# SSD phase of a hybrid encoder on one Trainium2 core: the low parts of the weights by an adding transfer, low products last, bias transfers spread

## The chip, the cores and the metric

One core of a Trainium2 chip runs the whole program in one launch. The time is microseconds of device time for that launch; lower is better. The kernel is written by hand against the engines: every engine has its own instruction list, and semaphores order them.

## What is computed

A two-layer encoder runs over two request groups (256 and 512 tokens, width 1024). Both layers also attend to 256 memory tokens per group. What matters here is layer 0, whose mixer is a bidirectional Mamba-2 scan (SSD):

```python
proj = h @ w_in                                   # 1024 -> z, x, B, C, dt, q_mem
xbc = silu(depthwise_conv_centred(xbc, conv_w, conv_b))
y_fwd = ssd_direction(xs, bm, cm, dt_f, dt_bias_f, a_log_f)
y_bwd = flip(ssd_direction(flip(xs), flip(bm), flip(cm), flip(dt_b), ...))
y = rmsnorm((y_fwd + y_bwd + d_skip[:, None] * xs) * silu(z), norm_g)
x = x + rmsnorm(concat([y, m]) @ w_out[i], post_g[i])
```

Layer 1 is a neighbourhood attention with a table of relative biases, `na_rpb`, for each of its 32 heads.

## The kernel before

**Products in split precision.** A matrix product with weights is done as three: a weight tile is split into a high part `Wh` (the weight rounded to the matrix engine's 32-bit format) and a low part `Wl` (weight minus high part); activations have a high and a low part too (`Hh`, `Hl`; `Mh`, `Ml`). TensorE adds high x high, high x low and low x high into one bank.

**Units.** Weights come in units of 512 KB (128 partitions x 1024 values). There are two slots of raw weights (`Wraw`) and two of parts (`Wh`, `Wl`), so unit k uses slot k mod 2. A dense unit (`pe_dense`, line 200) multiplies eight 128x128 blocks with the 256 prompt tokens (first span) and then with the 512 sample tokens (second span), 24 matmuls each. An output unit (`pe_out_tiles`, line 251) makes six tiles of 128 tokens x 512 columns with 6 matmuls each. Output units come in pairs.

**Who hands on what.** SyncE (SP) issues all loads in one order written by hand. `load_unit` (line 161) waits until unit k-2 has been split (semaphore `w_ready`), then loads unit k. GpSimd (POOL) runs `split_unit` (line 180): it waits until the raw unit has landed and until TensorE has finished unit k-2 (`unit_done`), rounds `Wraw` into `Wh` (line 188), waits for that, subtracts `Wh` from `Wraw` into `Wl` (line 191), and raises `w_ready`. TensorE waits for `w_ready` before the first matmul of a unit. So the split of unit k can run while TensorE works on unit k-1.

**The SSD phase** (`ssd_phase`, line 1448) runs over 16 pairs of heads, n = 0 to 15. In one step TensorE does the dense unit of x for the next pair (between its two spans it transposes this pair's x, line 1921), the states (line 1951), one dense unit of z, for some n one more dense unit for B or C, at even n from 2 to 12 a pair of output units, and then the output of the scan (lines 1980 and 1984). VectorE does the convolution taps (line 1329), scaling (line 1768), segments (lines 1785 and 1788), the products with C (line 1803), the decay products (lines 1745 and 1814), the carried states (line 1821), the low parts of the mixed output (line 1735) and the additions of output tiles (lines 296 and 298). ScalarE does evictions, exponentials and SiLU. In all the phase has 53 units: 37 dense and 16 output units.

**SP's order in one step** is: the x weights of step n+2's pair, weights for B or C, the z weights, output weights, then `load_ab` (a 1.5 MB broadcast of decay sums, which waits for ScalarE and VectorE). At n = 1 it also issues 15 transfers, and at n = 2 seven more, which spread the bias table in DRAM (`rp_dram` to `gs_dram` and `gp_dram`) for layer 1; layer 1 reads them over 350 us later.

Of the kernel before, what the change touches and what calls it, by code (L numbers as in the profile page):

```python
# [14 lines left out]
P = 128  # L15
D = 1024
KC = D // P
# [6 lines left out]
HEADS = 32  # L24
# [56 lines left out]
def encoder_kernel(nc, x_prompt, x_sample, mem_prompt, mem_sample, pre_g, post_g, mem_g, w_mem_kv, w_out,  # L81
# [3 lines left out]
    with ctx:  # L85
# [58 lines left out]
        passed, constants = sem("passed"), sem("constants")  # L144
        dve_c, act_c, pool_c = sem("dve_c"), sem("act_c"), sem("pool_c")
# [15 lines left out]
        def load_unit(sp, src, dims):  # L161
            s = U["sp"].k % 2
            dst = Wraw[:, s, :].rearrange("p (k c) -> p k c", k=dims)

            sp.wait_ge(w_ready, U["sp"].value + 1)
            settle(sp)
            sp.dma_start(dst, src).then_inc(raw_landed[s], 16)
            U["sp"].next()
# [25 lines left out]

        def settle(eng):

            eng.sem_inc(passed, 1)


        def pe_dense(pe, spans=SPAN, units=1, H=None, between=None):  # L200
# [8 lines left out]
            for t0, t1 in spans:  # L209

                pe.wait_ge(dense_free, h.value + 1)
                for k in range(KC):
                    for i, (w, x) in enumerate(((wh, hh), (wh, hl), (wl, hh))):
                        mm = pe.matmul(DB[h.k % 2][:, 0:t1 - t0], w[:, k, :], x[:, k, t0:t1],  # L214
                                       start=(k == 0 and i == 0), stop=(k == KC - 1 and i == 2))
# [35 lines left out]
        def pe_out_tiles(pe, tiles, mix=MIXED):  # L251
# [7 lines left out]
            for i in tiles:  # L259

                pe.wait_ge(out_added, o.value + 1)
                for k in range(2):
                    for j, (x, w) in enumerate(((hi, wh), (lo, wh), (hi, wl))):
                        mm = pe.matmul(A[4 + o.k % 2][:, :], x[k][:, i * P:(i + 1) * P], w[:, k, :],  # L264
                                       start=(k == 0 and j == 0), stop=(k == 1 and j == 2))
# [1182 lines left out]
        def ssd_phase(phase, pre, nxt, mixes):  # L1448
# [74 lines left out]
            unit0, half0, mix0 = pre.units - 4, pre.half - 8, MX["pe"].k + 4  # L1523

# [9 lines left out]
            def sync(sp):  # L1534
# [7 lines left out]
                for n in range(PAIRS):  # L1542
# [13 lines left out]
                    if n == 1:  # L1556
                        sp.wait_ge(padded, 32)
                        for rr in range(15):
                            src = bass.AP(rp_dram.tensor, (14 - rr) * 80 + 31, [[1200, HEADS], [-1, 16], [1, 32]])
                            sp.dma_start(gs_dram[:, :, rr, :], src).then_inc(expanded, 16)  # L1560
                    if n == 2:
                        for rr in range(7):
                            src = bass.AP(rp_dram.tensor, (10 - rr) * 80 + 31, [[1200, HEADS], [-1, 32], [1, 48]])
                            sp.dma_start(gp_dram[:, :, rr, :], src).then_inc(expanded, 16)
# [12 lines left out]
            def gpsimd(pool):  # L1577
                chain(pool, "pool")
                for _ in range(unit_index(PAIRS) - 4 + 2):
                    split_unit(pool)  # L1580
# [960 lines left out]
```

## Time and profile before

| | |
|---|---|
| median of three runs | 2144.1 us (2144.02 to 2144.78) |
| span of the profiled execution, first to last instruction | 2143.2 us |
| TensorE busy | 2099.4 us, 98% |
| VectorE busy | 1089.1 us, 51% (in the SSD phase 530 of 605 us) |
| GpSimd busy | 924.6 us, 43% |
| mean granted TensorE clock | 0.997 |

No time of its own is recorded for the profiled execution beside its span; the span stands 0.9 us under the median of the runs. Starts are counted from the start of the span. A line with square brackets shows how long the engine was idle before that instruction, and what released it. In groups of instructions, busy time is followed by the mean duration of one in ns. Consecutive matmuls overlap, so the rate of TensorE is read from the distance between starts and not from a matmul's own duration.

### The profile page before, as it was taken

The numbers are of one execution on the slowest core, as the hardware profiler recorded it, in microseconds if no ns is written. First come the engines' busy times: TensorE is split into PE (matmuls) and PEld (weight loads), VectorE is DVE, ScalarE is ACT, GpSimd is POOL, SyncE is SP. The second block draws the span as 40 slices with busy tenths as digits, with TensorE's granted clock in tenths as the row PEclk, the third lists the DMA queues.
The fourth block names the chain that finished last, engine by engine and source line by source line (L and its number), as shares of the span: only waits on it lengthen the run. The fifth ranks groups of instructions, "written<-read, shape, count | busy, mean of one in ns | idle before, by whom it ended". The sixth has DMA issues, their size and how long they took to land.

```text
span 2143.2 us, 31195 instructions
## 1 busy us (share of the span) xinstructions
PE 2099.4 (98%) x12580; PEld 1789.7 (84%) x12580; DVE 1089.1 (51%) x1866; ACT 800.1 (37%) x1943; POOL 924.6 (43%) x623
## 2 busy tenths in 40 slices
PE   8999999999999999999999999999999999999997
PEld 7888887788898888787788887888888888888885
DVE  4104332598898898897712233144333423541447
ACT  4123122465464555473322111143424323432343
POOL 5533332333343343325742332654454445544544
PEclk9999999999999999999999999999999999999999
DMA  5221112335232233235331111322131223123213
GB/s 189 90 68 53 51 50 74 137 98 143 80 109 80 70 118 100 78 119 173 125 125 50 50 50 50 96 87 68 59 88 59 68 59 96 40 68 86 69 50 118
DMA packets 206685, 184.19 MB, mean 86 GB/s; under 512 B 23916, under 2 KB 172684, under 8 KB 206541
## 3 DMA queue, kind: packets, MB, share of 16 engines
q1 hardware_dynamic: 206541, 182.20, 27.7%
q8 instruction: 100, 1.64, 0.3%
q14 instruction: 44, 0.36, 0.1%
HBM read 168.19 MB, written 12.21 MB: 84 GB/s over the span
## 4 chain that ended last, share of the span: by engine, by line
PE 50%; DVE 4%; issue 1%; ACT 0%; DMA 0%; POOL 0%; DVEq 0%; POOLq 0%; ACTq 0%
PE bank L214 25%; PE bank L264 9%; PE bank L574 6%; PE bank L2411 2%; PE bank L2439 2%; PE bank L1067 2%; PE bank L2422 2%; PE bank L1093 1%; DVE acc L944 1%; PE bank L1131 1%; DVE acc L940 1%; DMA R<-macc_dram 0%; PE bank L447 0%; DVE R L422 0%; PE bank L2483 0%
## 5 line engine op out<-in xcount | busy, mean ns | idle before, releaser
L188 POOL TENSOR_SCALAR Wh<-Wraw 128x1024 fp32r<-128x1024 f32 x217 | 245.9, 1133 | 1100.2 <-issue 755.2
L214 PE MATMUL bank<-Hh,Wh 128*128 128x512 f32 (+1 forms) x1936 | 664.6, 343 | 3.2 <-ACT R L817 1.4
L214 PE MATMUL bank<-Hl,Wh 128*128 128x512 f32 (+1 forms) x1936 | 652.0, 337 | 0.0
L214 PE MATMUL bank<-Hh,Wl 128*128 128x512 f32 (+1 forms) x1936 | 651.0, 336 | 0.0
L191 POOL TENSOR_TENSOR Wl<-Wraw,Wh 128x1024 fp32r<-128x1024 f32 x217 | 550.6, 2537 | 18.1
L214 PEld LDWEIGHTS bank<-Hh,Wh 128*128 128x128 f32 x1936 | 367.7, 190 | 51.0 <-issue 10.8
L214 PEld LDWEIGHTS bank<-Hh,Wl 128*128 128x128 f32 x1936 | 367.3, 190 | 39.0
L214 PEld LDWEIGHTS bank<-Hl,Wh 128*128 128x128 f32 x1936 | 367.9, 190 | 36.6 <-issue 1.7
L298 DVE TENSOR_TENSOR acc<-bank,acc 128x512 f32<-128x512 f32 x240 | 165.0, 690 | 166.3 <-PE bank L264 165.5
L264 PE MATMUL bank<-Wh,Mh 128*128 128x512 f32 x528 | 208.7, 395 | 8.7 <-DVE acc L298 7.6
L264 PE MATMUL bank<-Wh,Ml 128*128 128x512 f32 x528 | 205.7, 390 | 0.0
L264 PE MATMUL bank<-Wl,Mh 128*128 128x512 f32 x528 | 205.7, 390 | 0.0
L2161 POOL TENSOR_TENSOR R<-R 128x160 f32<-128x160 f32 (+2 forms) x160 | 108.8, 720 | 83.9 <-DVE R L2329 83.8
L1329 DVE SCALAR_TENSOR_TENSOR R<-R 128x770 f32<-128x770 f32 x96 | 125.9, 1312 | 13.6 <-ACT R L1268 11.8
L264 PEld LDWEIGHTS bank<-Wh,Mh 128*128 128x128 f32 x528 | 99.1, 188 | 36.8 <-DVE acc L298 14.2
L2293 DVE TENSOR_SCALAR R<-R 128x256 f32<-128x256 f32 (+2 forms) x192 | 126.3, 723 | 1.1
L960 DVE TENSOR_REDUCE R<-bank 128x2 f32<-128x512 f32 x24 | 16.6, 692 | 214.9 <-PE bank L1093 214.9
L2302 DVE TENSOR_TENSOR R<-bank,R 128x256 f32<-128x256 f32 (+1 forms) x32 | 24.2, 836 | 199.1 <-PE bank L2439 199.1
L2323 DVE CUSTOM_DVE_ANT_0 R<-bank,R 128x160 f32<-128x160 f32 (+2 forms) x192 | 57.9, 364 | 125.1 <-PE bank L2411 124.8
L246 ACT ACTIVATE R<-bank 128x512 f32<-128x512 f32 x62 | 37.2, 599 | 224.3 <-PE bank L214 224.3
L264 PEld LDWEIGHTS bank<-Wl,Mh 128*128 128x128 f32 x528 | 99.1, 188 | 21.0
L264 PEld LDWEIGHTS bank<-Wh,Ml 128*128 128x128 f32 x528 | 99.1, 188 | 19.6
(259 smaller groups left out, 3124.0 us busy)
## 6 DMA issues: line engine op xcount, KB each, us to landing
Wraw<-in_na_w_in_dram SPq DMA_DIRECT2D x80, 512.0 KB, 3.8
Wraw<-in_ssd_w_in_dram SPq DMA_DIRECT2D x57, 512.0 KB, 4.2
Wraw<-in_w_out_dram SPq DMA_DIRECT2D x48, 512.0 KB, 3.3
R<-acs_dram SPq DMA_DIRECT2D x16, 1536.0 KB, 6.8
Wraw<-in_w_mem_kv_dram SPq DMA_DIRECT2D x32, 512.0 KB, 3.9
R<-gs_dram SPq DMA_DIRECT2D x32, 128.0 KB, 3.5
R<-R SPq DMA_DIRECT2D x32, 128.0 KB, 3.6
macc_dram<-acc SPq DMA_DIRECT2D x1, 3072.0 KB, 11.5
```

The source lines that it names most:

```text
L188: pool.tensor_scalar(Wh[:, s, :], Wraw[:, s, :], 1.0, 1.0, ALU.mult, ALU.mult).then_inc(pool_c, 1)
L191: pool.tensor_tensor(Wl[:, s, :], Wraw[:, s, :], Wh[:, s, :].bitcast(F32), ALU.subtract)\
L214: mm = pe.matmul(DB[h.k % 2][:, 0:t1 - t0], w[:, k, :], x[:, k, t0:t1], start=(k == 0 and i == 0), stop=(k == KC - 1 and i == 2))
L264: mm = pe.matmul(A[4 + o.k % 2][:, :], x[k][:, i * P:(i + 1) * P], w[:, k, :], start=(k == 0 and j == 0), stop=(k == 1 and j == 2))
L298: dve.tensor_tensor(dst, A[4 + o.k % 2][:, :], dst, ALU.add).then_inc(out_added, 1)
L574: mm = pe.matmul(self.banks[t][:, :], x[:, 2 * j + k, tok], y[:, k, :], start=(j == 0 and k == 0 and p == 0), stop=(j == 3 and k == 1 and ...
L1067: mm = pe.matmul(V_BANK[t][:, :], x[:, 2 * j + k, tok], y[:, k, :], start=(j == 0 and k == 0 and p == 0), stop=(j == 3 and k == 1 and p == 2))
L1329: i = dve.scalar_tensor_tensor(o, x[:, k:k + w], self.cw[:, m + 24 * k:m + 24 * k + 1], o, ALU.mult, ALU.add)
L2161: i = pool.tensor_tensor(o, m, src, ALU.add)
L2293: i = dve.tensor_scalar(s, s, rinv[:, o, h:h + 1], None, ALU.mult)
L2323: i = dve.tensor_tensor_reduce(Sb[:, h, S_AT[b]:S_AT[b] + w], A[3 * h + bk][:, c0:c0 + w], Bm[:, h, m:m + w], 1.0, -3e38, ALU.add, ALU.max ...
L2411: mm = pe.matmul(A[3 * h + bk][:, c0:c0 + w], qF[f, q0:q0 + P], kF[f, k0:k0 + w], start=True, stop=True)
```

## The change

In the SSD phase alone, for its 53 units, GpSimd does the split in another way (`split_unit_by_dma`). It first writes the negated rounded weight into `Wl`, then issues a transfer that adds `Wraw` to `Wl` within SBUF, then rounds `Wraw` into `Wh` and raises `w_ready`. The transfer raises a new semaphore, `low_landed`. Before it starts a unit, GpSimd also waits until the transfer of the unit before has landed. SP waits for the transfer of unit k-2 before it loads unit k, since the transfer reads the raw slot. In these units TensorE does, in every span and every output tile, all products with `Wh` first and those with `Wl` last, and waits for `low_landed` ahead of the first of them.

The 22 bias transfers move in SP's order: two of the first 15 at each step n = 1 to 8 (one at n = 8), and one of the other seven at each step n = 9 to 15, each time behind `load_ab`.

```diff
@@ load_unit
             sp.wait_ge(w_ready, U["sp"].value + 1)
+            wait_low(sp, U["sp"].k - 2)
             settle(sp)
             sp.dma_start(dst, src).then_inc(raw_landed[s], 16)
@@ new functions
+        BY_DMA = {}
+
+        def low_count(unit):
+            first, last = BY_DMA["units"]
+            return unit - first + 1 if first <= unit < last else 0
+
+        def wait_low(eng, unit):
+            if low_count(unit):
+                eng.wait_ge(low_landed, 16 * low_count(unit))
+
+        def split_unit_by_dma(pool):
+            u = U["pool"]
+            s = u.k % 2
+            pool.wait_ge(raw_landed[s], u.base * 8 + 16 * (u.k // 2 + 1))
+            pool.wait_ge(unit_done, u.value + 1)
+            if low_count(u.k) > 1:
+                pool.wait_ge(low_landed, 16 * (low_count(u.k) - 1))
+            settle(pool)
+            CH["pool"].next()
+            pool.tensor_scalar(Wl[:, s, :], Wraw[:, s, :], -1.0, 1.0, ALU.mult, ALU.mult).then_inc(pool_c, 1)
+            pool.wait_ge(pool_c, CH["pool"].value)
+            pool.dma_start(Wl[:, s, :].bitcast(F32), Wraw[:, s, :], accum_op=ALU.add).then_inc(low_landed, 16)
+            pool.tensor_scalar(Wh[:, s, :], Wraw[:, s, :], 1.0, 1.0, ALU.mult, ALU.mult).then_inc(w_ready, 1)
+            u.next()
@@ pe_dense
-                for k in range(KC):
-                    for i, (w, x) in enumerate(((wh, hh), (wh, hl), (wl, hh))):
-                        mm = pe.matmul(DB[h.k % 2][:, 0:t1 - t0], w[:, k, :], x[:, k, t0:t1],
-                                       start=(k == 0 and i == 0), stop=(k == KC - 1 and i == 2))
+                by_dma = low_count(u.k)
+                terms = [(k, w, x) for k in range(KC) for w, x in ((wh, hh), (wh, hl), (wl, hh))]
+                if by_dma:
+                    terms.sort(key=lambda t: t[1] is wl)
+                for i, (k, w, x) in enumerate(terms):
+                    if by_dma and i == 2 * KC:
+                        wait_low(pe, u.k)
+                    mm = pe.matmul(DB[h.k % 2][:, 0:t1 - t0], w[:, k, :], x[:, k, t0:t1],
+                                   start=(i == 0), stop=(i == 3 * KC - 1))
@@ pe_out_tiles: the same with 6 terms, the wait ahead of the fifth (j == 4)
...
@@ ssd_phase
+            BY_DMA["units"] = pre.units, pre.units + unit_index(PAIRS) - 4 + 2
@@ ssd_phase, sync
                     if n == 1:
                         sp.wait_ge(padded, 32)
-                        for rr in range(15):
+                    if 1 <= n <= 8:
+                        for rr in range(2 * n - 2, min(2 * n, 15)):
                             src = bass.AP(rp_dram.tensor, (14 - rr) * 80 + 31, [[1200, HEADS], [-1, 16], [1, 32]])
                             sp.dma_start(gs_dram[:, :, rr, :], src).then_inc(expanded, 16)
-                    if n == 2:
-                        for rr in range(7):
-                            src = bass.AP(rp_dram.tensor, (10 - rr) * 80 + 31, [[1200, HEADS], [-1, 32], [1, 48]])
-                            sp.dma_start(gp_dram[:, :, rr, :], src).then_inc(expanded, 16)
+                    elif n >= 9:
+                        rr = n - 9
+                        src = bass.AP(rp_dram.tensor, (10 - rr) * 80 + 31, [[1200, HEADS], [-1, 32], [1, 48]])
+                        sp.dma_start(gp_dram[:, :, rr, :], src).then_inc(expanded, 16)
@@ ssd_phase, gpsimd
                 for _ in range(unit_index(PAIRS) - 4 + 2):
-                    split_unit(pool)
+                    split_unit_by_dma(pool)
```

## Rows read from the trace of the kernel before

**Rows 1.** Page, part 1: busy time, share of the span, instructions, by engine.
```profile
PE 2099.4 (98%) x12580; PEld 1789.7 (84%) x12580; DVE 1089.1 (51%) x1866; ACT 800.1 (37%) x1943; POOL 924.6 (43%) x623
```

**Rows 2.** Windows, SSD phase: stretch, length, busy by engine, granted clock, DMA share, GB/s.
```profile
405.00:1010.00 605.00, 591.49 (x3983) 514.69 (x3982) 530.10 (x749) 339.23 (x824) 229.03 (x113) 1.00 0.35 111
```

**Rows 3.** Timeline of TensorE, SSD phase: start, duration, instruction, idle before and its releaser.
```profile
440.50 0.44 PE L1980 MATMUL bank<-R 128*64 128x128 f32 x4 [1.69 <-DVE R L1821]
500.42 0.50 PE L264 MATMUL bank<-Wh,Mh 128*128 128x512 f32 x1 [0.93 <-DVE acc L296]
848.43 2.02 PE L1951 MATMUL bank<-R 128*128 128x128 f32 x16 [0.60 <-issue]
865.29 0.50 PE L264 MATMUL bank<-Wh,Mh 128*128 128x512 f32 x1 [2.43 <-DVE acc L298]
910.95 0.88 PE L1921 MATMUL bank<-ident,R 128*128 128x128 f32 x6 [1.40 <-ACT R L1277]
918.35 1.91 PE L1951 MATMUL bank<-R 128*128 128x128 f32 x15 [1.04 <-issue]
958.85 0.44 PE L1980 MATMUL bank<-R 128*64 128x128 f32 x4 [1.57 <-DVE R L1821]
974.51 0.47 PE L264 MATMUL bank<-Wh,S14h 128*128 128x512 f32 x1 [1.01 <-DVE acc L298]
```

**Rows 4.** Groups by line, GpSimd, 405 to 1010 us: busy us, mean ns, idle before.
```profile
L191 POOL TENSOR_TENSOR Wl<-Wraw,Wh 128x1024 fp32r<-128x1024 f32 x56 | 155.0, 2768 | 4.7
L188 POOL TENSOR_SCALAR Wh<-Wraw 128x1024 fp32r<-128x1024 f32 x57 | 74.8, 1311 | 373.7 <-issue 207.5 <-PE bank L214 68.1 <-DMA Wraw<-in_ssd_w_in_dram 60.3
```

**Rows 5.** Timeline of VectorE: the same instructions beside GpSimd work and without it.
```profile
421.28 5.54 DVE L1803 TENSOR_TENSOR R<-R 128x256 f32<-128x256 f32 x4
459.18 4.18 DVE L1329 SCALAR_TENSOR_TENSOR R<-R 128x770 f32<-128x770 f32 x4
830.86 7.50 DVE L1329 SCALAR_TENSOR_TENSOR R<-R 128x770 f32<-128x770 f32 x4
891.54 2.49 DVE L1803 TENSOR_TENSOR R<-R 128x256 f32<-128x256 f32 x4
900.63 9.11 DVE L1329 SCALAR_TENSOR_TENSOR R<-R 128x770 f32<-128x770 f32 x4
```

**Rows 6.** Timeline of GpSimd: three splits, with idle before and its releaser.
```profile
572.78 1.05 POOL L188 TENSOR_SCALAR Wh<-Wraw 128x1024 fp32r<-128x1024 f32 x1 [7.46 <-issue]
573.91 2.40 POOL L191 TENSOR_TENSOR Wl<-Wraw,Wh 128x1024 fp32r<-128x1024 f32 x1
...
831.70 1.09 POOL L188 TENSOR_SCALAR Wh<-Wraw 128x1024 fp32r<-128x1024 f32 x1 [18.41 <-DMA Wraw<-in_ssd_w_in_dram]
...
900.02 1.06 POOL L188 TENSOR_SCALAR Wh<-Wraw 128x1024 fp32r<-128x1024 f32 x1 [16.97 <-DMA Wraw<-in_ssd_w_in_dram]
```

**Rows 7.** Timeline of TensorE: a wait inside an output unit, and starts of two units.
```profile
573.56 0.39 PE L264 MATMUL bank<-Wl,Mh 128*128 128x512 f32 x1
573.79 0.39 PE L264 MATMUL bank<-Wh,Mh 128*128 128x512 f32 x1
...
580.77 0.39 PE L264 MATMUL bank<-Wh,Mh 128*128 128x512 f32 x1
...
838.58 0.39 PE L214 MATMUL bank<-Hh,Wh 128*128 128x256 f32 x1
...
839.04 0.28 PE L214 MATMUL bank<-Hh,Wh 128*128 128x256 f32 x1
839.15 0.28 PE L214 MATMUL bank<-Hl,Wh 128*128 128x256 f32 x1
```

**Rows 8.** Timeline of SP's queue: issue of seven `gp` transfers, of `load_ab` and of loads.
```profile
487.26 10.68 SPq L1564 DMA_DIRECT2D gp_dram<-rp_dram  x7
...
821.94 0.37 SPq L1217 DMA_DIRECT2D R<-acs_dram  x1
822.41 1.89 SPq L167 DMA_DIRECT2D Wraw<-in_ssd_w_in_dram  x2
```

**Rows 9.** DMA issues: count, KB each, median us from issue to landing.
```profile
Wraw<-in_ssd_w_in_dram SPq DMA_DIRECT2D x57, 512.0 KB, 4.2
R<-acs_dram SPq DMA_DIRECT2D x16, 1536.0 KB, 6.8
...
gp_dram<-rp_dram SPq DMA_DIRECT2D x7, 192.0 KB, 4.9
```

More of the change, by code:

```diff
@@ L144, in encoder_kernel @@
         passed, constants = sem("passed"), sem("constants")
+        low_landed = sem("low_landed")
         dve_c, act_c, pool_c = sem("dve_c"), sem("act_c"), sem("pool_c")
@@ L261, in pe_out_tiles @@
                 pe.wait_ge(out_added, o.value + 1)
[L262 to L265, printed above, removed]
+                by_dma = low_count(u.k)
+                terms = [(k, x, w) for k in range(2) for x, w in ((hi, wh), (lo, wh), (hi, wl))]
+                if by_dma:
+                    terms.sort(key=lambda t: t[2] is wl)
+                for j, (k, x, w) in enumerate(terms):
+                    if by_dma and j == 4:
+                        wait_low(pe, u.k)
+                    mm = pe.matmul(A[4 + o.k % 2][:, :], x[k][:, i * P:(i + 1) * P], w[:, k, :],
+                                   start=(j == 0), stop=(j == 5))
                 o.next()
```

## The prediction

> **What bounds the kernel now.** I read the page's busy line first: TensorE is busy 98% of the span [rows 1]. A change can therefore win only what TensorE idles, unless it takes matmuls away, and this one takes none. The windows confine it to the SSD phase: 605 us, TensorE busy 591.5, granted clock 1.00 (the 2.4 GHz level), so no clock is to be won either; VectorE is busy 530 us there, far more than in the rest [rows 1, 2]. Third, the timeline of TensorE in that phase, for its idle gaps: eight carry 10.7 us [rows 3]. Six name VectorE or an evident VectorE successor: "ACT L1277" at 910.95 is the SiLU behind the convolution taps of line 1329, and the two "issue" gaps stand before line 1951, whose operands come from line 1768 on VectorE. None of the eight waits for a split on GpSimd. So GpSimd is not late today; the question is what it does to VectorE.
>
> The timeline of VectorE answers that. Four instructions of line 1803 take 2.49 us at 891.54 but 5.54 at 421.28, where two GpSimd splits fall near; four taps of line 1329 take 4.18 us at 459.18 but 7.50 at 830.86 and 9.11 at 900.63, where two splits run back to back [rows 5, 6]. VectorE loses 3.05, 3.3 and 4.9 us in these three places. GpSimd's own work stretches as well: the subtraction takes 2.40 us alone and 2.77 in the mean of the phase, the rounding 1.05 and 1.31 [rows 4, 6]. The two engines hold each other up, and VectorE loses about what GpSimd needs for reading: 3.45 us a split (1.05 + 2.40) [rows 6].
>
> **Change 1, GpSimd's work.** The subtraction (2.40 us) goes, a second one-input pass (1.05 us) comes: 3.45 becomes 2.10 us a split, down 39%. What VectorE loses should fall by as much: 3.05 to 1.9, 3.3 to 2.0, 4.9 to 3.0. The issue of the transfer on GpSimd is shown by no row. The nearest are SP's: 1.53 us for one `gp` transfer (10.68/7) and 0.37 for `load_ab` [rows 8]; I take 1.0, so `w_ready` comes after about 1.13 + 1.0 + 1.13 = 3.3 us against 1.13 + 2.40 = 3.5 now, no difference. This is not below nothing, since it is an instruction that wasn't there.
>
> What it wins is on the path. Each gap in rows 3 closes if the VectorE chain ahead of it gets its length back. 440.50 (1.69): line 1803 alone lost 3.05 a little before, and 39% of that is 1.2, with a second stretched stage in the same chain; it mostly closes. 848.43 and 865.29 (0.60 + 2.43): VectorE lost 3.3 in the taps and met two more splits; closes mostly. 910.95 and 918.35 (1.40 + 1.04): 4.9 lost just before, back 1.9, and more because the second split must now wait for the first's transfer and moves away from the taps. 500.42 (0.93) and 974.51 (1.01) have VectorE as releaser too. 958.85 (1.57) stays: it follows a step in which VectorE begins only when TensorE is done. So 10.67 - 1.57 = 9.1 us can be won; I take 8.0. From below: if the issue holds VectorE up as the subtraction did, it is 0; from above 9.1.
>
> **Change 2, the low products' wait.** Nothing else stands on TensorE's queue but the matmuls behind it, so a late transfer stops TensorE, and everything after it waits. Satisfied waits cost nothing that can be seen: the first matmul of a tile stands behind a wait, and starts 0.23 us after its predecessor like any other [rows 7]. There are 2 x 37 + 6 x 16 = 170 of them.
>
> How late may the transfer be? Tightest in steady work is the second output unit of a pair (six of them): GpSimd starts at 572.78 and could issue at 573.91; TensorE starts the unit at 580.77 and needs `Wl` after four matmuls of 0.23, at 581.7. That leaves 7.8 us from issue to landing [rows 6, 7]. Other units have GpSimd a whole unit further ahead. How long does it take? No row has an adding transfer. It reads two times 512 KB and writes one. From below, a load of 512 KB lands after 4.2 us; from above, one of 1536 KB after 6.8 [rows 9], plus an issue of up to 1.5 [rows 8], 8.3. I take 5.5, nearer the lower row, since the bytes written are 512 KB. So in steady work the wait is covered by 2.3 us. The Trainium skill, page "DMA: Bandwidth & Descriptors", section "Anatomy of one DMA", gives for a GpSimd-issued transfer some 2.0 us plus bytes/436 GB/s; for 512 KB that is 3.2 us, an estimate by that page, and by it the late places of change 4 would vanish and the time be 2136.1. No run here shows it yet.
>
> **Change 3, SP's wait for the transfer.** Behind it on SP's queue stand all loads, `load_ab` and the bias transfers. A raw slot comes free at about 1.1 + 5.5 = 6.6 us after the split's start, not 3.5. Raw data is used a unit later than that and lands 4.2 us after issue [rows 9]; where GpSimd idles 7.46 us for TensorE and not for data, as before the split at 572.78 [rows 6], 3.1 us later is covered. Cost 0; without the cover, up to 3.1 at a step.
>
> **Change 4, bias transfers.** The bursts at n = 1 and 2 (the second holds SP 10.7 us) go; no gap in rows 3 hangs on them: won 0. What is added: one `gp` transfer behind `load_ab` in steps 9 to 15. Twice the next weights are late already: GpSimd waits 18.41 and 16.97 us for data at 831.70 and 900.02 [rows 6]. There SP issues 1.5 us later and the data queues behind 192 KB (4.9 us to landing alone, some of it in parallel): I take 2.7 us later. The split then starts at 834.4, the transfer goes out at 835.5 and lands at 841.0; TensorE began the unit at 838.58 and needs `Wl` after 16 matmuls of 0.12 (two neighbours start at 839.04 and 839.15), at 840.5 [rows 7]. Late by 0.5 us, and by about the same or more at 906. From below 0 (data no later), from above 4.2 each (landing after 8.3 with 2.7 late is 843.8, and `Wh` late too). I take 1.0 each, 2.0 in all.
>
> **Sum.** 2143.2 - 8.0 + 2.0 = 2137.2 us of span; the median of the runs is 0.9 above the profiled span: **2138.1 us**.
>
> **Rivals.**
> A. *No relief.* The issue on GpSimd, or the adding itself, holds VectorE up as long as the subtraction did; the gaps stay and the two late places come on top: 2144.1 + 0 to 2 = 2145. For it: GpSimd still makes two passes. Against: VectorE's losses go with reading time in every row.
> B. *The transfer is too slow* (slower than before). The point is 7.8 us. At 9 us six output units wait 1.2 (7) and the two late places 4 each (8): -8 + 7 + 8, 2151. Above about 10 us it is a rate: one split per 605/53 = 11.4 us is needed, and with each split waiting for the previous transfer, 12 + 1.1 us x 53 = 694 against 605, 2225. For it: three streams of 512 KB at once, beside 111 GB/s of other traffic. Against: 1536 KB land in 6.8.
> C. *VectorE holds up the making of the transfer's descriptors.* GpSimd's rounding stretches from 1.05 to 1.31 in the mean beside VectorE; if the issue, too, must wait for a VectorE operation, it comes up to one group later, 2.5 us by line 1803 [rows 5]: 5.5 + 2.5 = 8.0, 0.2 late in six units, 2.5 more at the two late places: 2138.1 + 1 + 5 = 2144. The Trainium skill, "SBUF — State Buffer", section "SBUF: two separate sides", has such a rule: while VectorE runs an operation that uses two ports, GpSimd cannot write descriptors, and it says a GpSimd-issued transfer then appears blocked. The stretched rows agree that the engines exclude each other; whether descriptors are hit no row shows.
> D. *The change does not do what it says*: `Wl` lands before `Wh` is ready and the order of products is idle; the time is then the forecast's without the late places, 2136.
>
> **How the numbers follow.** The forecast with D, 2134 to 2139.8: 52%. A and C, 2139.8 to 2148.4: 24%. B from 2148.4 to 2154: 10%; B beyond: 12%; better than 2134: 2%. The range 2134 to 2154 leaves out 14%. A measurement tells about 0.2% (4.3 us) from no change, so faster means under 2139.8 and slower over 2148.4: 0.54, 0.24, 0.22.
>
> **What would show it.** In the profile after: line 1803 and 1329 shorter beside splits; the gaps at lines 1980, 1951, 1921 and 264 gone but for the one near 958; the transfers landing under 7.8 us; new idle of TensorE before matmuls with `Wl` only in steps 12 and 14. Idle before `Wl` in every output pair shows B; unchanged VectorE durations show A; a GpSimd issue of 2 us or more shows C.

## The result and the profile after

The changed kernel takes 2132.56 us (2132.35 to 2134.68, five runs) beside 2144.1 for the kernel before on the same chip: a ratio of 0.9944, 95% interval [0.9932, 0.9956]. Run again beside the last experiments it gave 2133.92 and 0.9949 [0.9936, 0.9961]. It is faster, as forecast, but the time lies 5.5 us under the forecast of 2138.1 and 1.4 us under the lower end of the range, 2134; the second run lies 0.1 us under it, so the range was missed narrowly.

The page of after, part 1, and the windows of the SSD phase (stretch, length, busy by engine, granted clock, DMA share, GB/s), which answer [rows 1, 2]:

```profile
PE 2097.0 (98%) x12580; PEld 1790.2 (84%) x12580; DVE 1058.4 (50%) x1866; ACT 799.7 (37%) x1943; POOL 880.5 (41%) x676
...
405.00:1000.00 595.00, 589.56 (x3985) 515.50 (x3984) 498.44 (x749) 340.61 (x827) 187.57 (x166) 1.00 0.62 159
```

GpSimd is busy 41 us less and VectorE 32 us less (in a stretch 10 us shorter, as the phase is), although VectorE's program has not changed; the DMA share rises from 0.35 to 0.62. TensorE's waits from 400 to 1000 us of after (who, waited for whom: total us, times, longest):

```profile
PE bank L301 <- DVE acc L335: 2.0, 4, 0.7
PE bank L2019 <- DVE R L1860: 1.6, 1, 1.6
PE bank L1941 <- DVE acc L335: 1.0, 1, 1.0
PE bank L246 <- ACT R L277: 0.7, 1, 0.7
```

In before the same view adds up to 13.2 us. Of the gaps of [rows 3] the 1.57 at line 1980 is left (line 2019 now) and 0.60 of the one at 974.51; the other six are gone. No wait for `Wl` stands in the list; two small ones that it does not print come below. Line numbers of after: 1329 is 1366, 1803 is 1842, 1735 is 1774, 264 is 301, 214 is 246, 298 is 335.

**How the phase is measured.** TensorE runs 12580 matmuls in all these kernels. So I compare the start of the matmul at the same place of TensorE's program in two traces. From the one that starts at 398.05 us in before to the one at 1009.91 the kernel before needs 611.86 us, the changed kernel 601.37: the phase wins 10.5 us (11.0 in the second trace). By place:

| place in before, us | won there, us | gap of [rows 3], us |
|---|---|---|
| 440.50 | 1.7 | 1.69 |
| 500.42 | 1.1 | 0.93 |
| 848.43 | 0.8 | 0.60 |
| 865.29 | 2.7 | 2.43 |
| 910.95, 918.35 | 2.9 | 1.40 + 1.04 |
| 974.51 | 0.5 | 1.01 |
| all output units, about 0.15 each for most | about 1.2 | none shown |
| small gains and losses elsewhere, net | -0.4 | |

The seven gaps gave about 9.6 us. Outside the phase after stands 1.8 us ahead before it begins (0.3 won at the start of the program, 1.5 near 270) and loses 1.6 us behind it; the 1.5 and the 1.6 are TensorE's clock. Windows of before, then of after, the column ahead of the last two being the granted clock:

```profile
268.00:272.00 4.00, 4.00 (x32) 3.35 (x28) 0.98 (x3) 1.24 (x3) 0.00 (x0) 0.50 0.38 127
...
2094.00:2098.00 4.00, 3.67 (x16) 2.89 (x17) 3.69 (x11) 0.35 (x1) 0.00 (x0) 1.00 0.36 131
```

```profile
268.00:272.00 4.00, 4.00 (x34) 3.48 (x31) 1.09 (x3) 1.24 (x3) 0.00 (x0) 0.75 0.34 123
...
2082.00:2086.00 4.00, 3.93 (x10) 3.11 (x11) 2.91 (x10) 0.09 (x1) 0.00 (x0) 0.57 0.40 131
```

At 268 us before ran at the 1.2 GHz level for the whole window and after for half of it. Behind the same idle of 1.9 us (2094.33 in before, 2082.07 in after) after fell to that level and before did not. These differences change from one execution to the next (the second trace of the changed kernel, "after_again" below, shows 1.00 at 268 where the first shows 0.75), so I put them down to no part of the change, and compare kernels by the length of the phase.

### The profile page after: what moved, and what is told of

Read it like the earlier page. It is cut to its first block, busy times and chain, and to the rows that moved or that the text cites. A ratio compares the mean times of both kernels' runs of the same rounds, so it can differ in the third digit from the quotient of the medians.

```text
span 2132.7 us, 31300 instructions
## 1 busy us (share of the span) xinstructions
PE 2097.0 (98%) x12580; PEld 1790.2 (84%) x12580; DVE 1058.4 (50%) x1866; ACT 799.7 (37%) x1943; POOL 880.5 (41%) x676
## 4 chain that ended last, share of the span: by engine, by line
PE 50%; DVE 3%; issue 1%; ACT 0%; DMA 0%; POOL 0%; DVEq 0%; POOLq 0%; ACTq 0%
PE bank L246 25%; PE bank L301 9%; PE bank L611 6%; PE bank L2450 2%; PE bank L2478 2%; PE bank L1104 2%; PE bank L2461 2%; PE bank L1130 1%; DVE acc L981 1%; PE bank L1168 1%; DVE acc L977 1%; DVE acc L971 0%; PE bank L484 0%; PE bank L2522 0%; PE bank L1163 0%
## 5 line engine op out<-in xcount | busy, mean ns | idle before, releaser
L246 PE MATMUL bank<-Hh,Wh 128*128 128x512 f32 (+1 forms) x1936 | 653.0, 343 | 3.2 <-ACT R L854 1.4
L246 PE MATMUL bank<-Hl,Wh 128*128 128x512 f32 (+1 forms) x1936 | 640.7, 337 | 0.0
L246 PE MATMUL bank<-Hh,Wl 128*128 128x512 f32 (+1 forms) x1936 | 566.3, 336 | 0.0
L190 POOL TENSOR_SCALAR Wh<-Wraw 128x1024 fp32r<-128x1024 f32 x164 | 175.7, 1071 | 742.5 <-issue 553.6
L193 POOL TENSOR_TENSOR Wl<-Wraw,Wh 128x1024 fp32r<-128x1024 f32 x164 | 403.7, 2462 | 13.7
L246 PEld LDWEIGHTS bank<-Hh,Wl 128*128 128x128 f32 x1936 | 348.4, 190 | 38.6 <-DMA Wl<-Wraw 0.2
L216 POOL TENSOR_SCALAR Wl<-Wraw 128x1024 fp32r<-128x1024 f32 x53 | 67.7, 1277 | 379.6 <-PE bank L246 153.6
L301 PE MATMUL bank<-Wl,Mh 128*128 128x512 f32 x528 | 192.8, 391 | 0.0
L1366 DVE SCALAR_TENSOR_TENSOR R<-R 128x770 f32<-128x770 f32 x96 | 117.7, 1226 | 16.8 <-ACT R L1305 14.9
```

Of the source, the lines that this page charges most:

```text
L190: pool.tensor_scalar(Wh[:, s, :], Wraw[:, s, :], 1.0, 1.0, ALU.mult, ALU.mult).then_inc(pool_c, 1)
L193: pool.tensor_tensor(Wl[:, s, :], Wraw[:, s, :], Wh[:, s, :].bitcast(F32), ALU.subtract)\
L216: pool.tensor_scalar(Wl[:, s, :], Wraw[:, s, :], -1.0, 1.0, ALU.mult, ALU.mult).then_inc(pool_c, 1)
L1366: i = dve.scalar_tensor_tensor(o, x[:, k:k + w], self.cw[:, m + 24 * k:m + 24 * k + 1], o, ALU.mult, ALU.add)
```

## What became of VectorE and GpSimd

VectorE in after at the places of [rows 5]: the product with C that took 5.54 us at 421.28, and the taps of 830.86 (7.50) and 900.63 (9.11).

```profile
419.44 2.49 DVE L1842 TENSOR_TENSOR R<-R 128x256 f32<-128x256 f32 x4
...
825.80 6.05 DVE L1366 SCALAR_TENSOR_TENSOR R<-R 128x770 f32<-128x770 f32 x4
...
891.88 6.06 DVE L1366 SCALAR_TENSOR_TENSOR R<-R 128x770 f32<-128x770 f32 x4
```

GpSimd in after: a split with nothing beside it, and the two late places, with idle before and its releaser:

```profile
568.37 1.05 POOL L216 TENSOR_SCALAR Wl<-Wraw 128x1024 fp32r<-128x1024 f32 x1 [7.70 <-PE bank L246]
569.72 0.87 POOL L218 DMA_DIRECT2D Wl<-Wraw  x1 [0.30 <-POOL Wl L216]
570.32 1.35 POOL L219 TENSOR_SCALAR Wh<-Wraw 128x1024 fp32r<-128x1024 f32 x1
...
827.02 1.76 POOL L216 TENSOR_SCALAR Wl<-Wraw 128x1024 fp32r<-128x1024 f32 x1 [18.96 <-DMA Wraw<-in_ssd_w_in_dram]
829.08 0.86 POOL L218 DMA_DIRECT2D Wl<-Wraw  x1 [0.30 <-POOL Wl L216]
...
892.56 1.25 POOL L216 TENSOR_SCALAR Wl<-Wraw 128x1024 fp32r<-128x1024 f32 x1 [18.44 <-DMA Wraw<-in_ssd_w_in_dram]
894.11 0.86 POOL L218 DMA_DIRECT2D Wl<-Wraw  x1 [0.30 <-POOL Wl L216]
894.71 1.35 POOL L219 TENSOR_SCALAR Wh<-Wraw 128x1024 fp32r<-128x1024 f32 x1
898.88 1.04 POOL L216 TENSOR_SCALAR Wl<-Wraw 128x1024 fp32r<-128x1024 f32 x1 [2.82 <-DMA Wl<-Wraw]
```

The split is ready after 3.30 us (568.37 to 571.67). Of the taps' four instructions (4.18 us without company [rows 5]) 1.9 us are lost in each of the two places, instead of 3.3 and 4.9. At 898.88 the second split waits for the first one's transfer and falls behind the taps, where in before both fell into them.

**A figure for the hold-up.** For each line and shape of VectorE I take the median of its instructions beside which GpSimd does nothing, and sum what those beside GpSimd's passes took above it. The instructions are the same in all kernels, by their place in VectorE's program: those that run from 405 to 1000 us in before. Before: 75.9 us; after: 43.2, which is 43% less (39% was forecast). The expectations below were written with an earlier count of this figure, which gave about 80 for before, 48 for after, 34 for transfer_behind and 88 for wh_two_inputs, where this one gives 75.9, 43.2, 29.8 and 95.7. Beside the issue of a transfer alone there is no excess: 0.0 us in sum over 21 instructions in after.

**The transfer.** Group of its 53 instructions in after (min, median, max, the last line of the same view from 405 to 1000 us):

```profile
L218 POOL DMA_DIRECT2D Wl<-Wraw x53: 865/878/1022, 398.6 to 958.4; - x53
...
DMA to landing us min/median/max: 4.5/4.6/11.6
```

The median hides a second group: 13 transfers take 7.4 to 11.6 us. The slowest goes out 0.6 us behind a store of 3072 KB at 406.31, the other twelve 0.4 to 3.5 us behind `load_ab`, for instance the one issued at 844.40, which lands 9.5 us later, behind SP's issue at 843.28, and the one at 908.90 (10.2 us) behind 908.54:

```profile
843.28 0.37 SPq L1254 DMA_DIRECT2D R<-acs_dram  x1
843.70 0.53 SPq L1603 DMA_DIRECT2D gp_dram<-rp_dram  x1
...
908.54 0.37 SPq L1254 DMA_DIRECT2D R<-acs_dram  x1
908.96 0.53 SPq L1603 DMA_DIRECT2D gp_dram<-rp_dram  x1
```

TensorE's first matmul with the low part there starts at 854.99 and 919.18:

```profile
854.99 0.39 PE L301 MATMUL bank<-Wl,Mh 128*128 128x512 f32 x1
...
919.18 0.50 PE L301 MATMUL bank<-Wl,Mh 128*128 128x512 f32 x1
```

The first landed 1.1 us in time. The second landed at 919.14, and the matmul starts 0.04 us behind that. The same 0.04 stands in the dense unit at 428 us, whose transfer lands at 430.56:

```profile
430.60 1.22 PE L246 MATMUL bank<-Hh,Wl 128*128 128x256 f32 x8
```

In both traces of the changed kernel these two starts stand 0.04 us behind the landing, and TensorE loses 0.1 to 0.3 us there against before: it did wait for the low part, by less than the list of waits prints. Worked out so for every unit, the time to spare is 2.5 to 2.9 us in six of the second output units of a pair, 0 to 2.1 in eight other output units (the first ones of pairs among them), 0 in the dense unit at 428 us, 1.1 to 5 in ten dense units, and 6 to 12.5 in the rest.

The Trainium skill, "DMA: Bandwidth & Descriptors", "Anatomy of one DMA", gives 2.0 us plus bytes/436 GB/s, by which 512 KB would be 3.2 us, an estimate; the shortest of the 53 took 4.5, so the measured time decides.

## The experiments

The theory after the first comparison (theory 1): VectorE is held up less because GpSimd reads less, and all else is worth nothing. The rivals: the new order and earlier hand-over win (1), or the spread bias transfers do (2).

| kernel | median, us | ratio to before, 95% interval | phase won, us | VectorE held up, us |
|---|---|---|---|---|
| before | | | 0 | 75.9 |
| after (second run) | 2133.9 | 0.9949 [0.9936, 0.9961] | 10.5 (11.0) | 43.2 (43.7) |
| bias_only | 2146.0 | 1.0007 [0.9998, 1.0017] | -1.9 | 76.8 |
| order_only | 2144.1 | 0.9996 [0.9986, 1.0005] | -1.8 | 76.0 |
| early_high | 2143.7 | 0.9997 [0.9988, 1.0007] | -1.2 | 76.9 |
| one_input | 2132.1 | 0.9939 [0.9925, 0.9954] | 12.9 | 31.6 |
| no_bias | 2140.4 | 0.9980 [0.9971, 0.9990] | 4.2 | 43.7 |
| wh_two_inputs | 2164.7 | 1.0097 [1.0082, 1.0112] | -19.5 | 95.7 |
| transfer_behind | 2133.7 | 0.9951 [0.9936, 0.9965] | 9.9 | 29.8 |
| low_not_last | 2136.2 | 0.9964 [0.9952, 0.9977] | 7.8 | 41.7 |
| gs_spread | 2133.6 | 0.9948 [0.9935, 0.9962] | 10.2 | 42.7 |
| mixed | 2134.7 | 0.9954 [0.9942, 0.9967] | 9.3 | 33.3 |
| two_inputs_behind | 2148.5 | 1.0020 [1.0011, 1.0029] | -4.4 | 64.1 |

Each ratio is to runs of before on the same occasion, whose median was 2145.4 us for the first four experiments, 2145.2 for the next four and 2144.1 for the last four; so kernels of different occasions are compared by ratio. The phase is from one trace each; the two traces of after differ by 0.5 us in it. A negative number is a longer phase than in before.

**bias_only**: the kernel before with the diff's part in SP's list alone.

> The kernel before with the bias transfers spread as in the changed kernel, nothing else. Theory 1 (the win is VectorE no longer held up by GpSimd's two-input subtraction): no gap of TensorE in rows 3 hangs on these transfers, so the time is that of before, 2144 within 1.5 us, and the gaps at 440 (1.69), 865 (2.43), 911 (1.40) and 918 (1.04) are still there. Rival 2 (the bursts cost time now and spreading them wins it): 2140 or less. The forecast's change 4 (one more transfer ahead of late weight loads costs 1.0 us in each of two places): 2146, though here the low part needs no transfer, so that it could only be read from weights that land later at about 832 and 900.

1.0007 [0.9998, 1.0017]: no gain, as theory 1 and not rival 2 has it. The gaps do not all stay: the taps near 865 and 911 come out better (3.5 us won in the two), and 4.6 us are lost at 932: 3.6 in a wait for VectorE, and most of the rest by TensorE's clock behind it (granted 0.58 from 931 to 935 us). There the weights land later behind a `gp` transfer, so that the two-input pass falls on a tap that an output tile's addition waits behind. What is won or lost by moving a split is again VectorE's time.

**order_only**:

```diff
+                terms.sort(key=lambda t: t[1] is wl)   # units of the phase, no transfer, no wait
```

> The kernel before with the products of the SSD phase in the new order (all with the high part first, those with the low part last in each span and tile); the split is that of before, with no transfer and no new wait, and the bias transfers stand as before. Theory 1: the order alone gives nothing to VectorE, the gaps of rows 3 stay, 2144 within 1 us; if the 0.1 to 0.2 us that the changed kernel wins in each of its 16 output units comes from the order, it is 1 to 2 us less, 2142.5. Rival 1 (the order of the products is what wins): 2133 to 2136.

The order wins nothing: 0.9996 [0.9986, 1.0005], VectorE held up 76.0 us as in before (75.9). The 0.15 us per output unit do not appear either, so they are not the order's. The phase is 1.8 us longer in this trace; 1.6 of that is TensorE's clock behind the gap of 2.4 us near 865, granted 0.52 from 863.5 to 867 us, where before has the same gap and 1.00 behind it.

**early_high** (against the kernel before; order and waits as in the changed kernel):

```diff
-            pool.tensor_scalar(Wh[:, s, :], Wraw[:, s, :], 1.0, 1.0, ALU.mult, ALU.mult).then_inc(pool_c, 1)
+            pool.tensor_scalar(Wh[:, s, :], Wraw[:, s, :], 1.0, 1.0, ALU.mult, ALU.mult).then_inc(w_ready, 1)
...
-            pool.tensor_tensor(Wl[...], Wraw[...], Wh[...].bitcast(F32), ALU.subtract).then_inc(w_ready, 1)
+            pool.tensor_tensor(Wl[...], Wraw[...], Wh[...].bitcast(F32), ALU.subtract).then_inc(low_landed, 16)
```

> No adding transfer: GpSimd rounds into Wh and raises w_ready at once, then subtracts into Wl as before and raises the second semaphore; order of products, waits for the low part and SP's wait as in the changed kernel, bias transfers as before. Theory 1 (GpSimd's two-input pass holds VectorE up): GpSimd reads as much as before, so the gaps stay: 2144 within 1.5 us, VectorE's taps of line 1329 keep a mean near 1.3 us. Rival 1 (high parts handed on earlier, low parts behind their own wait): w_ready comes 2.4 us earlier in each split; 2133 to 2136.

2143.7, as theory 1 has it; VectorE is held up 76.9 us. Handing the high part on 2.4 us earlier and waiting for the low part late is worth nothing as long as the subtraction stays on GpSimd. Rival 1 falls.

**one_input**:

```diff
-            pool.tensor_tensor(Wl[...], Wraw[...], Wh[...].bitcast(F32), ALU.subtract).then_inc(w_ready, 1)
+            pool.tensor_scalar(Wl[...], Wraw[...], 0.0, 1.0, ALU.mult, ALU.mult).then_inc(w_ready, 1)
```

> The kernel before with the subtraction in the SSD phase replaced by a one-input pass of the same size (Wl gets the raw weight times zero, so the low products of the weights are left out of the result); no transfer, no new wait, order and bias transfers as before. Theory 1: GpSimd reads 2.1 us a split as in the changed kernel and VectorE is relieved as much: 2133 to 2136, gaps at 440, 865, 911, 918 and 974 gone. Rivals 1 and 2 (order, early hand-over, or bias transfers win): 2144 less what the shorter split alone hands on earlier, 2143 to 2145.

2132.1: without transfer, wait, order or spread, the shorter pass alone gives the whole win and 2.4 us more of the phase than the change. Of the gaps of [rows 3] only the one of 1.57 at 958.85 is left. The taps take 1095 ns in the mean, 1299 in before and 1202 in after. Groups by line of VectorE in this kernel, then in after (busy us, mean ns | idle before):

```profile
L1341 DVE SCALAR_TENSOR_TENSOR R<-R 128x770 f32<-128x770 f32 x85 | 93.1, 1095 | 3.8 <-ACT R L1280 2.2
```

```profile
L1366 DVE SCALAR_TENSOR_TENSOR R<-R 128x770 f32<-128x770 f32 x85 | 102.2, 1202 | 4.9 <-ACT R L1305 3.2
```

**no_bias**: the changed kernel with SP's list as in before.

> The changed kernel with the bias transfers in their two bursts again (15 at n = 1, 7 at n = 2). Theory 1: the spread is worth nothing and costs nothing: the changed kernel's 2132.6 within 1.5 us. Forecast of change 4: 2.0 us less, 2130.6. Rival 2 (spreading wins): 2135 or more.

Theory 1 and the forecast missed, and rival 2's "2135 or more" came: 2140.4, a loss of 6.3 us in the phase against after, 3.3 of it at one matmul. Waits of TensorE in this kernel (four of its list), and SP's queue and GpSimd there:

```profile
PE bank L246 <- POOL Wh L219: 3.2, 1, 3.2
PE bank L301 <- DVE acc L335: 2.7, 3, 1.3
...
PE bank L246 <- DMA Wl<-Wraw: 0.4, 1, 0.4
PE bank L301 <- DMA Wl<-Wraw: 0.2, 1, 0.2
```

```profile
453.25 14.41 SPq L1598 DMA_DIRECT2D gs_dram<-rp_dram  x15
467.78 1.16 SPq L169 DMA_DIRECT2D Wraw<-in_ssd_w_in_dram  x2
...
472.95 1.05 POOL L216 TENSOR_SCALAR Wl<-Wraw 128x1024 fp32r<-128x1024 f32 x1 [19.29 <-DMA Wraw<-in_ssd_w_in_dram]
```

The z weights stand behind 15 transfers, and GpSimd gets them at 472.95 (463.67 in after, where two transfers stand ahead). In before it gets them at 471.81 and is ready at 475.96, when TensorE comes (476.01).

The shorter pass alone does not make the burst late: one_input has it, the same burst, and the gap at 440 won, and TensorE does not wait at this unit. It comes at 473.90, and GpSimd starts at 469.55. SP's queue and GpSimd in one_input:

```profile
452.49 12.20 SPq L1572 DMA_DIRECT2D gs_dram<-rp_dram  x15
...
469.55 1.26 POOL L201 TENSOR_SCALAR Wh<-Wraw 128x1024 fp32r<-128x1024 f32 x1 [15.47 <-DMA Wraw<-in_ssd_w_in_dram]
```

What no_bias has beside is the adding transfer. It goes out at 451.45, ahead of `load_ab`, which lands after 8.2 us instead of 6.0, and SP needs 14.41 us for the 15 issues instead of 12.20 (early_high, without a transfer: 6.5 and 12.72); the weights behind them come 3.4 us later than in one_input, while TensorE is 0.9 us further ahead. No run takes the transfer away here and leaves the rest, so this is read from the two traces. Of what else is lost up to 513 us, two waits for low parts cost about 1 us, and the rest is small waits for VectorE. This is the one interaction in the change: the spread is worth nothing alone (bias_only) and about 6 us together with the adding transfer.

**wh_two_inputs**:

```diff
-            pool.tensor_scalar(Wh[:, s, :], Wraw[:, s, :], 1.0, 1.0, ALU.mult, ALU.mult).then_inc(w_ready, 1)
+            pool.tensor_tensor(Wh[...], Wraw[...], one, ALU.mult).then_inc(w_ready, 1)   # one: the tile of ones
```

> The changed kernel with Wh made by a two-input pass on GpSimd (raw weight times a tile of ones, same result), so that GpSimd reads as long as before the change, with transfer, order, waits and bias transfers as changed. Theory 1: VectorE is held up as before and the gaps come back: 2140 to 2145. Rival 1 (transfer, order and early hand-over win): 2133 to 2135, the two-input pass costing only a hand-over 1.3 us later, which is hidden.

Right in direction, wrong in size: not back at before but 20 us behind it. VectorE is held up 20 us more than in before, though its two-input passes are no longer (2.72 us in the mean, 2.77 in before), and that goes to the path in full. Place accounts for it. TensorE's waits of this kernel, and VectorE and GpSimd beside an output unit:

```profile
PE bank L303 <- DVE acc L337: 17.8, 18, 2.1
```

```profile
577.00 2.69 POOL L220 TENSOR_TENSOR Wh<-Wraw,ones 128x1024 fp32r<-128x1024 f32 x1
...
586.49 2.69 POOL L220 TENSOR_TENSOR Wh<-Wraw,ones 128x1024 fp32r<-128x1024 f32 x1
```

```profile
578.19 2.33 DVE L1368 SCALAR_TENSOR_TENSOR R<-R 128x770 f32<-128x770 f32 x1
...
587.71 2.30 DVE L1368 SCALAR_TENSOR_TENSOR R<-R 128x770 f32<-128x770 f32 x1
```

Between an output unit's additions VectorE does a tap of 1.01 us. The two-input pass starts 2.0 us after the split's start, behind the issue, where it is 1.1 in before, and meets that tap: 2.3 us, and the next tile waits 1.0. In before the subtraction runs from 573.91 to 576.31 [rows 6] and has only 0.36 us left when the tap starts:

```profile
575.95 1.18 DVE L1329 SCALAR_TENSOR_TENSOR R<-R 128x770 f32<-128x770 f32 x1
```

1.18 against 1.01 us: 0.17 us, and in after, where no pass reaches it, this tap takes 1.01. That is where the 0.15 us per output unit come from.

**transfer_behind**:

```diff
-            pool.wait_ge(pool_c, CH["pool"].value)
-            pool.dma_start(Wl[...].bitcast(F32), Wraw[...], accum_op=ALU.add).then_inc(low_landed, 16)
             pool.tensor_scalar(Wh[:, s, :], Wraw[:, s, :], 1.0, 1.0, ALU.mult, ALU.mult).then_inc(w_ready, 1)
+            pool.wait_ge(pool_c, CH["pool"].value)
+            pool.dma_start(Wl[...].bitcast(F32), Wraw[...], accum_op=ALU.add).then_inc(low_landed, 16)
```

> The changed kernel with the transfer issued behind the rounding, so that w_ready comes 0.87 us earlier and the transfer 1.3 us later. By the traces the second output unit of a pair has about 8 us and the transfer lands in 4.6: theory 1 says 2132.6 within 1 us, with no idle of TensorE before matmuls with Wl. Rival B (the wait for the low part is tight): over 2136, idle at Wl in the six output pairs.

The time is the same, but by two effects that cancel. VectorE is held up 29.8 us instead of 43.2: with the passes back to back the taps at 892 take 5.50 instead of 6.06. And TensorE waits 1.9 us for low parts in two output units (0.2 in a dense one); the first of them:

```profile
855.42 0.74 PE L301 MATMUL bank<-Wl,Mh 128*128 128x512 f32 x2 [1.10 <-DMA Wl<-Wraw]
```

So my "no idle before matmuls with Wl" was wrong: I had the second output unit in mind, and this is a first one, whose transfer runs beside `load_ab`.

**low_not_last**:

```diff
-                    terms.sort(key=lambda t: t[1] is wl)
-                    if by_dma and i == 2 * KC:
+                    if by_dma and i == 2:
```

> The changed kernel with the products in the order of before (high x high, high x low, low x high for each block), the wait for the low part ahead of the first low product, so two matmuls into the unit. The low part lands about 5.5 us after GpSimd's issue and the units are split a unit ahead: theory 1 says hidden except where weights are late (833 and 899), where TensorE needs Wl 1.4 to 1.7 us earlier and would idle up to 1 us each: 2132.6 to 2135, with the 0.1 to 0.2 us per output unit lost again if they come from the order. Rival (the order carries the win): 2140 or more.

2136.2, 2.7 us of the phase lost, and in three waits for `Wl`, as said; but only one of them is at a place that I had named. The interval of the ratio overlaps that of after; the loss is read from the trace.

```profile
429.22 0.39 PE L244 MATMUL bank<-Hh,Wl 128*128 128x256 f32 x1 [1.69 <-DMA Wl<-Wraw]
463.44 0.39 PE L244 MATMUL bank<-Hh,Wl 128*128 128x256 f32 x1 [0.25 <-DMA Wl<-Wraw]
...
900.09 0.39 PE L244 MATMUL bank<-Hh,Wl 128*128 128x256 f32 x1 [0.49 <-DMA Wl<-Wraw]
```

The order pays for the transfer's landing time, and is worth nothing without a transfer (order_only).

**gs_spread**: the changed kernel with the seven `gp` transfers in a burst at n = 2.

> The changed kernel with the seven gp transfers in their burst at n = 2 again, the first 15 still spread. The changed kernel with both bursts lost 3.3 us at one unit near 473, where the weights stood behind the first burst, and some 2 more up to 513. Theory (the first burst is what makes weights late once TensorE comes earlier): most of the loss is gone, 2133 to 2135, TensorE does not wait near 473, and at most 1 us is lost near 500. Rival (the second burst costs as much): 2136 or more. Forecast of change 4 (a gp transfer ahead of late weights costs 1.0 us each at about 835 and 898): 2.0 less than the changed kernel, 2130.6.

2133.6 and 10.2 us of the phase: the second burst costs nothing, and spreading the `gp` transfers neither. The 6.3 us of no_bias belong to the first burst alone.

**mixed**:

```diff
+            ahead = u.k - BY_DMA["units"][0] in OUTPUT_UNITS    # transfer ahead of the rounding only here
```

> The changed kernel with the transfer behind the rounding in the 37 dense units and ahead of it in the 16 output units. With the transfer behind everywhere VectorE lost 34 us beside GpSimd and not 48, but TensorE waited 1.9 us for low parts in two output units. Theory (back-to-back passes hold VectorE up less, and only output units need the transfer early): 9.9 + 1.9 = 11.8 us won in the phase where the changed kernel wins 10.5, so 1.3 less than the changed kernel's time, 2131.3. Rival (what VectorE gets back is no longer on the path): the same as the changed kernel within 0.5 us, 2132.6.

No better: 9.3 us of the phase. VectorE is held up 10 us less than in after, and up to 850 the phase wins 1.1 us more than in the first trace of after (0.5 more than in the second). But a first output unit waits 1.04 us for its low part at 855, and 1 us more is lost up to 902, 0.3 of it in a wait for a low part in a dense unit. Its transfer goes out at 844.37, as in after (844.40), but lands after 11.1 us instead of 9.5. The load of output weights, which SP holds back until an earlier low part has landed, goes out at 842.54 (839.85 in after), so that it, `load_ab` and the transfer all run at once. So here change 3's wait costs something. SP's queue in this kernel:

```profile
842.54 0.37 SPq L169 DMA_DIRECT2D Wraw<-in_w_out_dram  x1
843.00 0.41 SPq L1262 DMA_DIRECT2D R<-acs_dram  x1
```

**two_inputs_behind**: wh_two_inputs with the transfer moved as in transfer_behind.

> The changed kernel with Wh made by a two-input pass (raw weight times ones) directly behind the first pass, and the transfer issued behind both. The two-input pass behind the issue came to 2164.7. Theory 1 with position (a pass that starts behind the issue costs VectorE more than one directly behind another): VectorE loses about 80 us beside GpSimd as before the change, the gaps of before come back, and the transfer 2.1 us later than in the changed kernel costs waits for Wl in about eight units of which seven are first output units, some 8 us by their margins: 2144 + 8 = 2152, with idle before Wl in the trace. Rival (reading time alone sets it, place does not matter): VectorE loses 88 as with the issue between, 2165 or more with the waits on top.

2148.5, not 2165: with the same passes, only put back to back, the phase gains 15 us over wh_two_inputs, although TensorE now waits 6.8 us for `Wl` (5.0 in three dense units, 1.8 in two output units, and not in seven first output units as I expected). VectorE is held up 64.1 us, less than in before; that splits can no longer run one directly behind another may be why, which no run shows. Place counts beside duration.

**after_again**: the changed kernel once more.

> The changed kernel itself, beside the three above on the same chip: 2132.6 within 1 us. Its trace tells which small differences between the first two traces come back: the step of 1.8 us near 270 and the loss of 1.6 near 2085, both outside the changed phase, should differ from one execution to the next; the 10.5 us won between 400 and 1000 should come back within 0.5.

The phase wins 11.0 us, 0.5 more than in the first trace. Near 270 it wins 3.1 us over before, where the first trace won 1.5, and it loses 1.7 at the start, where the first won 0.3. The loss near 2085 came back whole, where I expected it to differ; in the traces of order_only, early_high, transfer_behind, low_not_last and mixed it is absent.

## What of the forecast held, and which steps failed

**The mechanism holds.** TensorE's idle time was the only thing to win, VectorE its cause, and GpSimd's two-input pass the cause of that: one_input gives the win alone, and early_high and order_only none. Rival A is excluded by the taps' durations in after and by the issue, beside which VectorE loses nothing. What failed are terms of the sum: two were mis-sized, one was left out, and one rested on a chance difference.

**Step "I take 8.0".** The seven gaps gave about 9.6 us, above even the 9.1 of the sum, though 0.6 of the one at 974.51 is left. A printed idle counts from the end of the matmul before, which is printed with 0.39 us while the next would start 0.23 after it; so most of these gaps cost some 0.16 more than printed (2.43 gave back 2.59, 1.40 gave 1.56). Taking less than the whole was not borne out either: relief of some 2 us in each chain closes a gap of 1 to 2.5 whole. The second half of the reason was right, too: at 898.88 the second split waits for the first's transfer and leaves the taps.

**A term left out.** Losses of 0.17 us in a tap of each output unit stand in no gap of [rows 3], and add up to about 1.2 us, less 0.4 of small losses.

**Step "2.0 in all" for the late places: 0.** Each of its parts was too dear. SP issued the `gp` transfer in 0.53 us, not 1.53: the 10.68 us of the burst [rows 8] held two issues of 2.1 and 4.0. The split started at 827.02; in before it was 831.70 [rows 6], and TensorE is 5.0 us ahead there, so the data are 0.4 us later and not 2.7 (1.3 in the second place). The transfer landed after 4.5 us, not 5.5. TensorE needed `Wl` at 835.5 and 899.7, and had it 1.9 and 1.1 us before. The steps "data queues behind 192 KB" and "I take 5.5" failed together; the second rested on the middle between two plain loads.

**The sum by its own steps.** 6.0 us were forecast for the phase; it won 10.5: 2.0 from the late places, 1.6 from the gaps and 0.9 from the output units less small losses. That is 4.5. Outside the phase the clock's gains and losses cancel: the span fell by 10.5, from 2143.2 to 2132.7. The last 1.0 of the 5.5 us is the step "the median of the runs is 0.9 above the profiled span": after's median is 0.1 below its span. Each of the five executions of after is 1.7 to 2.0 us above its own span, and the profiled one was the slowest of them (2134.68), so the 0.9 set a median against one execution's span. With it on after's span the time would be 2133.6: this 1.0 is chance. The lowest sum that the steps allow is 2143.2 - 9.1 + 0 + 0.9 = 2135.0; below it the measured time has 1.4 from the phase and this 1.0.

**Change 2** cost 0.1 to 0.3 us in each of two units, and `w_ready` after 3.3 us and the issue of 0.87 (1.0 taken) are as forecast. But "tightest is the second output unit" was wrong. These units have 2.5 to 2.9 us to spare (2.3 forecast); the first units of a pair had only 0 to 2.1, because their transfers run beside `load_ab` and take 8 to 10 us. Nothing in the rows of single transfers showed that two at once take that long. That it cost no more was close: transfer_behind, 1.3 us later, waits 1.9. So rival B was nearer than its 7.8 us suggested, at a place that the forecast did not name.

**Change 3 and 4.** "No gap hangs on them: won 0" is true of the kernel before (bias_only), and false of the kernel with the adding transfer (no_bias): there the first burst costs 6.3 us. The question "what is late next" was put for VectorE and not for the weights, and the transfer was priced by its own landing and not by what it does to the loads beside it. It did not hurt the sum, since the change has both parts.

**Rival C.** The issue took 0.87 to 1.02 us in every unit, and VectorE lost nothing beside it. The Trainium skill, "SBUF — State Buffer", "SBUF: two separate sides", has GpSimd shut out from writing descriptors while VectorE runs an operation in a two-port performance mode, which is narrower than the prediction has it. In these 53 issues no trace of that is seen; whether any of VectorE's operations beside them ran in such a mode no row shows. **Rival D** is excluded by low_not_last: the order is needed in three units.

## What to carry to other kernels

When an engine that is not the bound slows another that is, price its work by what the other loses beside it, instruction by instruction, and look also at gaps too small to be listed. When a change adds a transfer, walk through the loads that it runs beside: a burst that cost nothing may be the next stall. And a transfer's landing time is to be read beside the largest transfer that goes out at the same time, not from its median.

## What the runs showed of the hardware

An adding transfer of 512 KB within SBUF lands 4.5 us after its issue at the earliest (4.6 in the median), and after 7.4 to 10.2 us when a broadcast of 1536 KB goes out 0.4 to 3.5 us ahead of it. It holds up VectorE by nothing that can be measured: in after, 292 of VectorE's instructions run while such a transfer is under way and no pass of GpSimd runs, and none takes more than 0.01 us longer than the median without.

A pass of GpSimd holds up a tap of line 1329 until the pass ends. In all 14 traces 287 of these taps (1.02 us alone) were lengthened by more than 0.08 us in the phase, and every one ended 0.80 to 0.83 us after the end of the pass that it met, one-input or two-input. So a tap loses what is left of the pass when it starts, less about 0.2 us. Two taps, each with its pass:

```profile
901.92 3.03 DVE L1329 SCALAR_TENSOR_TENSOR R<-R 128x770 f32<-128x770 f32 x1
...
901.16 2.97 POOL L191 TENSOR_TENSOR Wl<-Wraw,Wh 128x1024 fp32r<-128x1024 f32 x1
```

```profile
917.83 3.56 DVE L1368 SCALAR_TENSOR_TENSOR R<-R 128x770 f32<-128x770 f32 x1
...
917.92 2.64 POOL L220 TENSOR_TENSOR Wh<-Wraw,ones 128x1024 fp32r<-128x1024 f32 x1
```

The first (before) starts 0.76 us into a pass that began right behind another, ends 0.82 us after it, and loses 2.0 us. The second (wh_two_inputs) starts 0.1 us ahead of a pass that began behind the issue, ends 0.83 us after it, and loses 2.5. For one-input passes it is 0.66 (transfer_behind) and 1.2 (after). This is why place counts: a pass behind an issue meets the next tap with its whole length, and a pass right behind another is under way when the next tap starts. The same passes with the issue between them, or behind them, gave 2164.7 and 2148.5 us.

The same idle of TensorE need not have the same clock behind it: behind 2.4 us near 865 before kept 1.00 and order_only fell to 0.52 over 3.5 us, which cost 1.6 us.
